# ScalarE's lower-half copy of u put behind two square roots in the RWKV-7 recurrence of a decoder trunk

## The edit

In ScalarE's `iteration`, the call of `copy_ub(s)` is moved from ahead of `std_y(before)` and `norm_of(n)` to behind them. The instructions and their waits are otherwise the same.

```diff
                 copy_left(q, 0)
-                if s:
-                    copy_ub(s)
                 if before:
                     std_y(before)
                 if n:
                     norm_of(n)
+                if s:
+                    copy_ub(s)
                 copy_left(q, 1)
```

## The computation

```python
kk = (k * k_k).reshape(B, S, H, N)
kk = kk / jnp.maximum(jnp.sqrt(jnp.sum(kk * kk, axis=-1, keepdims=True)), 1e-12)
def step(state, inp):                       # y = _wkv7(r, decay, k, v, kk, kk * a)
    r_t, w_t, k_t, v_t, kk_t, b_t = inp
    sa = jnp.einsum('bhij,bhj->bhi', state, -kk_t)
    state = (state * w_t[:, :, None, :] + sa[..., None] * b_t[:, :, None, :]
             + v_t[..., None] * k_t[:, :, None, :])
    return state, jnp.einsum('bhij,bhj->bhi', state, r_t)
mean = jnp.mean(y, axis=-1, keepdims=True)
var = jnp.mean(jnp.square(y - mean), axis=-1, keepdims=True)
y = (y - mean) * lax.rsqrt(var + GN_EPS)
```

## The kernel as it stood

| what | value |
|---|---|
| median of 3 runs | 1417.91 us (1416.32 to 1425.18) |
| profiled execution, its own time | 1417.91 us |
| its span | 1416.2 us |
| TensorE matmul busy | 1333.5 us, 94% |
| VectorE busy | 673.3 us, 48% |
| ScalarE busy | 513.3 us, 36% |
| GpSimd busy | 590.0 us, 42% |
| chain that ended last, by engine | TensorE 75%, VectorE 17%, ScalarE 4% |

### One profiled run, no edit

The page is one execution under the profiler, slowest core; times in us unless marked ns, Lnnn a source line. Parts: engine busy times, 40 slices in busy tenths (PEclk is TensorE's granted clock), DMA queues, the critical chain, the costliest instruction groups (busy, mean ns, idle before and its releaser), DMA issues.

```text
span 1416.2 us, 22922 instructions
## 1 busy us (share of the span) xinstructions
PE 1333.5 (94%) x9193; PEld 1078.6 (76%) x9193; DVE 673.3 (48%) x871; ACT 513.3 (36%) x879; POOL 590.0 (42%) x356
## 2 busy tenths in 40 slices
PE   7989999999999979999977999998799999999996
PEld 6878888888888862477755887877679888888885
DVE  3475811112444476056457787782581111244447
ACT  4443233232323220524333677664323232322230
POOL 5344344444444460035532454543434444444440
PEclk9999999999999989999997999996999999999999
DMA  7224243333533321434531112011334333233321
GB/s 268 75 75 133 75 119 104 89 104 87 147 113 106 92 79 53 178 119 149 192 115 51 32 47 68 26 32 46 120 89 120 90 103 93 85 111 97 95 68 60
DMA packets 108974, 138.22 MB, mean 98 GB/s; under 512 B 6162, under 2 KB 81986, under 8 KB 108900
## 3 DMA queue, kind: packets, MB, share of 16 engines
q1 hardware_dynamic: 104292, 120.37, 28.3%
q10 hardware_dynamic: 4608, 16.78, 3.2%
HBM read 122.45 MB, written 14.68 MB: 97 GB/s over the span
## 4 chain that ended last, share of the span: by engine, by line
PE 75%; DVE 17%; ACT 4%; issue 2%; SPq 1%; DMA 1%; POOL 0%; ACTq 0%; DVEq 0%; POOLq 0%
PE bank L1402 34%; PE bank L1454 8%; PE bank L1455 8%; PE bank L1456 8%; DVE a_lo L983 3%; PE bank L1547 2%; PE bank L1564 2%; DVE gram L1263 2%; DVE x_tok L1011 2%; DVE x_tok L1009 2%; DVE stats L1000 1%; PE bank L1637 1%; DVE x_tok L1026 1%; ACT w_hi L569 1%; DVE v_tok L1011 1%
## 5 line engine op out<-in xcount | busy, mean ns | idle before, releaser
L397 POOL TENSOR_TENSOR w_lo<-raw,w_hi 128x1024 fp32r<-128x1024 f32 x184 | 455.3, 2481 | 646.4 <-ACT w_hi L569 637.0
L569 ACT ACTIVATE w_hi<-raw 128x1024 fp32r<-128x1024 f32 x184 | 193.5, 1056 | 291.7 <-PE bank L1402 279.8
L1402 PE MATMUL bank<-w_hi,a_hi 128*128 128x512 f32 x896 | 279.8, 393 | 17.0 <-DVE a_lo L983 12.0
L1402 PE MATMUL bank<-w_lo,a_hi 128*128 128x512 f32 x896 | 276.8, 390 | 0.0
L1402 PE MATMUL bank<-w_hi,a_lo 128*128 128x512 f32 x896 | 276.5, 390 | 0.0
L1454 PE MATMUL bank<-xT_hi,w_hi 128*128 128x512 f32 (+1 forms) x640 | 236.9, 370 | 0.0
L1455 PE MATMUL bank<-xT_lo,w_hi 128*128 128x512 f32 (+1 forms) x640 | 236.1, 369 | 0.0
L1456 PE MATMUL bank<-xT_hi,w_lo 128*128 128x512 f32 (+1 forms) x640 | 236.1, 369 | 0.0
L983 DVE TENSOR_TENSOR a_lo<-big,a_hi 128x512 fp32r<-128x512 f32 x64 | 140.7, 2204 | 182.5 <-ACT a_hi L588 179.4
L1402 PEld LDWEIGHTS bank<-w_hi,a_hi 128*128 128x128 f32 x896 | 166.1, 188 | 59.1 <-issue 17.5
L1402 PEld LDWEIGHTS bank<-w_lo,a_hi 128*128 128x128 f32 x896 | 168.7, 188 | 35.5
(11 more groups left out here) (219 smaller groups left out, 1422.1 us busy)
## 6 DMA issues: line engine op xcount, KB each, us to landing
raw<-in_ffn_w SPq DMA_DIRECT2D x128, 512.0 KB, 3.9
raw<-in_rw_w_rkv SPq DMA_DIRECT2D x24, 512.0 KB, 3.6
proj<-stage ACTq DMA_DIRECT2D x24, 512.0 KB, 2.6
raw<-in_gm_w_in SPq DMA_DIRECT2D x16, 512.0 KB, 4.0
early<-proj SPq DMA_DIRECT2D x8, 1024.0 KB, 6.4
raw<-in_gm_w_out SPq DMA_DIRECT2D x8, 512.0 KB, 3.6
raw<-in_rw_w_o SPq DMA_DIRECT2D x8, 512.0 KB, 3.7
late<-proj SPq DMA_DIRECT2D x8, 512.0 KB, 4.0
```

What stands on the lines that cost most here:

```text
L397: nc.gpsimd.tensor_tensor(w_lo[:, j, :], raw[:, j, :], w_hi[:, j, :].bitcast(F32), ALU.subtract).then_inc(w_lo_ready, 1)
L569: nc.scalar.activation(w_hi[:, j, :], raw[:, j, :], ACT.Copy).then_inc(w_hi_ready, 1)
L1402: last = nc.tensor.matmul(bank[2 * t + h][:], a[:, j, tok], w[:, j, h * HALF:(h + 1) * HALF], start=start and a is a_hi and w is w_hi, sto ...
```

## Measured

Change in run time: +0.84%.

The change made the kernel slower by 0.84%: the median of seven runs is 1432.41 us (1427.71 to 1434.05) against 1418.63 us before, and the ratio is 1.0084 with a 95% interval of 1.0062 to 1.0105. By the ratio that is 11.9 us (13.8 us between the medians), at least twice the 5.8 us of the forecast sum. The profiled execution took 1430.15 us, with a span of 1428.4 us.

The account below looks back on a forecast made before the run. The prediction took the recurrence's chain of waits, mostly over TensorE and VectorE with ScalarE's `us` copy between TensorE work, as the bound. Five steps at 0.87 and two at 0.7 us: 1417.9 + 5.8 = 1423.7 us, range 1419.5 to 1427.0.

Parts of the forecast that it names:

- forecast sum: Seven recurrence steps with a preceding step: five at 0.87 us and two at 0.7, about 5.8 us of slowdown.
- The copy would start 0.87 us late: ScalarE's lower-half copy of `us`, now behind table load and two square roots (1.60 us), starts near 818.6 instead of 817.73.
- The y product and the sums on TensorE and VectorE behind it would move by that: TensorE's next products, the second growth level and VectorE's `grown` sum all shift by the copy's 0.87 us delay.
- The offset in two steps: In two steps with the table load on the chain, part of the delay is offset, leaving 0.7 us each.
- The strongest case for no slowdown: Earlier roots free the keys' normalisation, 1.1 us in each of two load-bound steps; late y product finds slack: 1415.7 us, little weight.

## Looking back

### Why the prediction was wrong

The forecast was 1423.7 us, in a range of 1419.5 to 1427.0; measured were 1432.41 us. The direction was right, and the time came out within 1%, to which the forecast gave 0.95, but the forecast loss was half of what came or less.

**The main cause.** TensorE's y product (`y_rest`) needs ScalarE's copy of the lower half of `us`. The late copy leaves TensorE idle for 0.9 us in five of the seven steps that have this product and for 0.2 us in the first, and the granted clock of TensorE falls from its full level to half behind that idle time in five of the first six; before the change it did so in one. With TensorE kept busy through the same wait by four products of constants, and nothing else altered, the kernel took 1423.86 us in place of 1432.41, and the mean clock over the six steps rose from 0.92 to 1.00. With two such products, which leave at most 0.30 us idle, it took 1419.88 us. The other way round, the kernel before with only its copy made 0.93 us late, and the square roots still behind it, took 1429.55 us.

**The copy would start 0.87 us late.** Right where a table load stands ahead of the roots: 0.88 us by ScalarE's timeline (from 0.76 to 1.64 us behind the preceding copy). In the last of the seven steps there is no load, the root fits into the gap ahead of the copy, and neither the copy nor the y product was late. The forecast counted a delay there.

**The y product and the sums on TensorE and VectorE behind it would move by that, five steps at 0.87 and two, in which the table load had been on the chain of waits, at 0.7, 5.8 us in all.** The size is near as the price of the delay alone. With the copy equally late and the clock full, six traced steps took 169.0 us against 163.5 us, so 5.5 us. The offset in two steps did not come: the two steps in question grew by 1.5 and 0.8 us. With the copy in time, but four extra products (1.0 us) ahead of the y product, the six steps took 169.6 us, 6.1 us more for six such delays.

**The step that failed** is the one that the sum took for granted: that the products behind the new wait would "move by that", each as long as before. The sum has no term for the clock. The traces supply it: the six steps took 180.9 us with the change and 169.0 us with the same late copy and the wait half filled, so the falls cost 11.9 us, between 1.4 and 3.0 us in each of five steps. The kernel before had one fall too, worth 3.1 us. Hence 5.5 + 11.9 - 3.1 = 14.3 us for the six steps; the rest of the span gave back 2.1 us. That TensorE would wait could be read from the trace before: the y product started 0.05 us behind the end of the copy, so a copy that is 0.87 us late had to leave TensorE idle for about as long, in a stretch with the clock at 1.00.

**The strongest case for no slowdown**, slack behind the y product and an earlier norm, did not come. The norm was written 1.35 us earlier against the rest of the step (the forecast said 1.1, from no row), but VectorE's reciprocal of it started only 0.13 us earlier, as a sum and a transpose stood ahead of it there. Where the clock stayed full, the step still grew by 0.8 us.

The Trainium skill, "TensorE: Matmul & The Clock Gate", section "A second HAM failure mode: psum-queue depth-cycling", describes a kernel where TensorE "micro-idles between MM groups frequently enough that HAM oscillates" between the half and the full clock (MM is a matmul, HAM the block that gates the clock). That kernel's products are in bf16 and it idles for another reason; the traces here show the same going to and fro in fp32: with 0.6 to 0.95 us idle ahead of the y product in each step, the clock went to 0.50 and back in five steps of six.

**What stays open.** Why the clock did not fall behind one of the 0.95 us waits, in the change and in the kernel with the slow copy alike, and did fall in the first step, where TensorE waited only 0.19 us for the copy behind 0.41 us of other idle time, was not tested. Nor was what share of the cure is the shorter wait and what share the added work, since the filling does both. Differences of 3 to 4 us ahead of the first step, between traces of kernels that are the same up to there, went with some 10 us more at the lower clock; their cause is open too.

### What to carry to other kernels

When a change makes a busy TensorE wait, price the wait twice: its own length, and the chance that the clock falls behind it; here 0.9 us of waiting cost about 0.8 us and then, in most steps, 1.4 to 3.0 us more. Look for the copy that TensorE needs next and keep table loads and small square roots behind it. A wait that can't be avoided may be worth filling, even with useless products: that took 8 us off the changed kernel at no change of its order. Judge such a trial by the steps that it touches as well as by the total, since parts of this kernel that no trial touched moved by 3 to 4 us.

### What was not expected of the hardware

The clock fell behind waits of 0.9 us, in steps where TensorE was otherwise busy (29.2 of 30.9 us). With the wait filled down to 0.18 to 0.30 us it did not fall in the traced run. Four of the five falls lasted some seven microseconds, and in them a y product of 2.00 us took 3.0 to 3.5 us; the fifth, which began 2.5 us behind the start of its y product, lasted half as long. The kernel before also has a wait of 0.7 us in nearly every step (TensorE for `tok_ar`), and behind one of them its own single fall came, at 881.2 us:

```profile
881.13 0.43 PE L1603 MATMUL bank<-ident,tok_ar 128*128 128x128 f32 x1 [0.69 <-DVE tok_ar L1207]
```

Four extra products per step, 1.0 us of TensorE work each time, made the changed kernel faster by 8 us.
